# Eight-core hybrid decoder trunk: wider token-major projections, a reordered gating loop, and a last norm shared with GpSimd

## The chip, the cores and the metric

The kernel runs on all 8 cores of one Trainium2 chip. Each core computes one of the 8 sequences of the batch and exchanges nothing with the others. The metric is the device time of the slowest core in microseconds (us), lower being better. A core has TensorE (PE, matmuls), VectorE (DVE), ScalarE (ACT), GpSimd (POOL) and the queue engine SP, which only issues DMAs here.

## The reference, cut to what matters

```python
for layer in range(4):                                  # D = 1024, S = 2048, batch 8
    h = rmsnorm(x, g_norm[layer])
    a_u, a_v, a_gate, q, k, v, b_gate, gate_logits = split(h @ w_in[layer])
    v_n = rmsnorm(gelu(a_v), g_v)                       # over the 1024 channels of a token
    mixed[g] = tril(w_s[g]) @ v_n[chunk of 128, g] + b_s[g]      # 8 groups g of 128 channels
    y_a = gelu(a_u) * mixed * silu(a_gate)
    y_b = dilated_attention(q, k, v) * silu(b_gate)     # 16 heads of 64, three dilations
    g_a, g_b = sigmoid(gate_logits)
    x = x + (g_a * (y_a @ w_proj_a) + g_b * (y_b @ w_proj_b)) @ w_out
return rmsnorm(x, g_final)                              # fp32
```

## The kernel before

A core keeps the residual `XT` (fp32) and the normed input `HT` (bf16) channel-major in SBUF: 8 tiles of 128 channels (`ct`) by 2048 tokens, the tokens being worked on as four blocks `s` of 512. There is no scheduler. Each engine has one program written out by hand (`tensor_program`, `scalar_program`, `vector_program`, `gpsimd_program`, `sync_program`), executed in the order of its text, and the engines meet at semaphores alone: `begin` makes TensorE wait until the last use of a PSUM bank was evacuated (`evac`), `end` signals that a group is done (`pe`).

Weights come as chunks of 1024 x 256 through four slots of `W`, converted from fp32 to bf16 by DMAs that GpSimd issues (L1168). `acquire` waits for the next slot, `release` frees one for a later chunk. One layer runs on TensorE in this order:

- `v_rows`: attention's V, token-major, in 32 groups. A group gives 128 tokens by 512 channels: the stationary operand is a slice of `HT`, the moving one the weights. The 512 columns are two chunks of 256, so that a group is 16 matmuls of 256 columns (2 chunks x 8 `ct`).
- attention (heads, scores, products), the branch's gate `bg`, and the merge `mb`.
- `av`: the gMLP branch's V, token-major, 32 groups of the same form; ACT takes the gelu and the sum of squares, DVE multiplies by the gain.
- the gating loop, called a2 here: for each of 8 channel groups g, `a2_u` makes U(g), four projections of 8 matmuls of 512 columns in banks 0 to 3; `a2_g` makes the gate G(g), four such projections in banks 4 to 7; `a2_m` makes the mixing M(g), 4 x 4 matmuls of 128 columns, again in banks 0 to 3. The order is U(0) G(0), then U(g+1) M(g) G(g+1). M(g, s) goes into the bank that U(g+1, s) has just used, so it waits for ACT's gelu of U(g+1, s). DVE's order is g(0), then m(g), g(g+1): m(g) is 4 additions of the bias and 4 products of mixing and U, g(g) is 4 pairs of products of gate and U (L1070, L1075).
- the merge `ma`: four gate-logit groups for n=0, then `ya_ready`, which waits for DVE's last products of M(7), then the products with `w_pa`.
- the output projection `wo` (`out_group`), whose sums DVE adds to `XT` (L837), and in it the statistics of the next norm: ACT squares `XT` (`squares`), TensorE sums the squares over channels with a matrix of ones (`stats`), DVE scales them (`variance`, L846), ACT makes Ln and Exp (`rstd`).

After the last layer the final norm is in place: `norm(NL, s)` is 8 DVE instructions (L863), one for each `ct`, each reading `XT` and `RSTD` from SBUF. SP then sends `XT` out in 16 DMAs of two tiles each (L1236), in the order of s. The tail of DVE's program is

```python
for n in range(8):
    out_group(3, n)
    if n == 1: norm(NL, 1)
    if n == 3: variance(NL, 2)
    if n == 5: norm(NL, 2, 0, 4)
norm(NL, 2, 4, 8); variance(NL, 3); norm(NL, 3)
```

GpSimd computes nothing in this kernel. It issues the weight DMAs and then has finished.

Of the kernel before, what the change touches and what calls it, by code (L numbers as in the profile page):

```python
# [29 lines left out]
class Mem:  # L30


    def __init__(self, nc):
        self.arena = nc.alloc_sbuf_tensor("arena", [128, 212480 // 2], BF16)
        self.top = 0
        self.XT = self.new([8, S], F32)
        self.HT = self.new([8, S], BF16)
        vy = self.top
        self.VY = self.new([8, S], BF16)
        self.VN = self.VY.rearrange("p g (c f) -> p g c f", c=16)  # L40
        r = self.top
# [12 lines left out]
        self.GF = self.at(self.top - 256, [8], F32)
        self.TRI = self.new([128], F32)
        self.DIST = self.new([TABLE], F16)
        self.MULT = self.new([TABLE], BF16)
        self.ONES = self.new([128], BF16)
        t = self.top
        self.SQ = [[self.at(vy + (i * 8 + ct) * 1024, [512], BF16) for ct in range(8)] for i in range(2)]  # L60
        self.RSTD = [self.at(vy + 16384 + i * 2048, [512], F32) for i in range(4)]
        self.VST = [self.at(t + i * 1536, [4, 192], BF16) for i in range(6)]
        self.PT = [self.at(t + i * 2048, [2, 512], BF16) for i in range(NPT)]
        self.DD = [self.at(o, [512], F32) for o in (t + 12288, r + 38912)]
        self.MK = [self.at(t + 14336 + i * 2304, [2, TABLE], BF16) for i in range(2)]
        self.RAW = [self.at(o, [512], F32) for o in (r, r + 2048, r + 8192, r + 10240, r + 31744, r + 33792, r + 35840, t + 14336)]
        self.WSM = self.at(t + 10752, [8, 128], BF16)
        self.BSR = self.at(t + 12800, [8, 128], F32)
        self.T1 = [self.at(t + i * 1024, [512], BF16) for i in range(4)]
        self.GG = [self.at(t + i * 2048, [512], F32) for i in range(4)]  # L70
        self.SSQ = self.at(t + 8192, [2, 16], F32)
        self.JUNK = self.at(t + 8704, [512], BF16)
        self.UU = [self.at(t + i * 4096, [S], BF16) for i in range(2)]
        self.SGT = [self.at(t + 8704 + i * 1024, [512], BF16) for i in range(2)]
        self.GVB = self.at(r + 32768, [1024], F32)
        self.WST = self.at(r + 36864, [8, 128], F32)
# [140 lines left out]
def tensor_program(eng, m, ps, sem, v, n_chunks):  # L217
    state = dict(chunk=0)
# [11 lines left out]
    def end(key, ins):  # L230
        ins.then_inc(sem["pe"], 1)
        v.groups += 1
        v.done[key] = v.groups

    def mm(out, lhsT, rhs, start, stop):
        return eng.matmul(out, lhsT=lhsT, rhs=rhs, start=start, stop=stop, skip_group_check=True)  # L236

    def acquire():
        i = state["chunk"]
        state["chunk"] += 1  # L240
        eng.wait_ge(sem["w"][i % NSLOT], 16 * (i // NSLOT + 1))
        return m.W[i % NSLOT]

    def release(n=1):
        v.freed += [v.groups] * n

# [18 lines left out]
        bankset[0] = 4 - b  # L265
        return b

    v_weights = []

    def v_rows(l, n0, n1):  # L270

        for n in range(n0, n1):
            half, i = v_group(l, n)
            if n == 0 or n == (8 if l else 4):
                v_weights[2 * half:2 * half + 2] = [acquire(), acquire()]
            if half == 0 and i % 4 == 0:
# [3 lines left out]
            for j in range(2):  # L280
                for ct in range(8):
                    ins = mm(ps[bank][:, j * 256:(j + 1) * 256], m.HT[:, ct, i * 128:(i + 1) * 128],
                             v_weights[2 * half + j][:, ct, :], ct == 0, ct == 7)
            end(("v", l, half, i), ins)
            if n in (19 if l else 23, 31):
                release(2)

# [9 lines left out]
    for l in range(NL):  # L297
# [186 lines left out]
        merge("mb", yb_ready)  # L484

        for hb in range(2):
            wv = [acquire(), acquire()]
            for i in range(16):
                bank = 4 + i % 4
                begin(("av", l, hb, i), bank)  # L490
                for j in range(2):
                    for ct in range(8):
                        ins = mm(ps[bank][:, j * 256:(j + 1) * 256], m.HT[:, ct, i * 128:(i + 1) * 128],
                                 wv[j][:, ct, :], ct == 0, ct == 7)
                end(("av", l, hb, i), ins)
            release(2)

        a2w = {}
# [1 line left out]
        def a2_weight(kind, g):  # L500
            if g % 2 == 0:
                a2w[kind] = acquire()
            return a2w[kind]
# [5 lines left out]
            if g % 2:  # L509
                release()  # L510

        def a2_g(g):
            w = a2_weight("g", g)
            for s in range(4):
                project(("g", l, g, s), 4 + s, w, (g % 2) * 128, s)
            if g % 2:
                release()

        def a2_m(g):
# [8 lines left out]
                end(("m", l, g, s), ins)  # L528

        a2_u(0)  # L530
        a2_g(0)
        for g in range(8):
            if g < 7:
                a2_u(g + 1)
            a2_m(g)
            if g < 7:
                a2_g(g + 1)
        bankset[0] = 4

        def ya_ready():  # L540
# [294 lines left out]
def vector_program(eng, m, ps, sem, v):  # L835
# [72 lines left out]
    for l in range(NL):  # L908
# [216 lines left out]
        if l + 1 < NL:  # L1125
            out_rows(1, 0)
            variance(l + 1, 0)
            variance(l + 1, 1)
            out_rows(1, 1)
            norm(l + 1, 0)  # L1130
            out_rows(1, 2)
            norm(l + 1, 1)
            out_rows(1, 3)
            v_rows(l + 1, 0, 2)
            variance(l + 1, 2)
            variance(l + 1, 3)
            v_rows(l + 1, 2, 6)
            norm(l + 1, 2)
            v_rows(l + 1, 6, 10)
            norm(l + 1, 3)  # L1140
            v_rows(l + 1, 10, 32)
        else:
            for n in range(8):
                out_group(2, n)
                if n == 3:
                    variance(NL, 0)
                    variance(NL, 1)
                if n == 5:
                    norm(NL, 0)
            for n in range(8):  # L1150
                out_group(3, n)
                if n == 1:
                    norm(NL, 1)
                if n == 3:
                    variance(NL, 2)
                if n == 5:
                    norm(NL, 2, 0, 4)
            norm(NL, 2, 4, 8)
            variance(NL, 3)
            norm(NL, 3)  # L1160


def gpsimd_program(eng, m, sem, v, d, chunks):

    for i, w in enumerate(chunks):
        if i >= NSLOT:
            eng.wait_ge(sem["pe"], v.freed[i - NSLOT])
        eng.dma_start(out=m.W[i % NSLOT], in_=w.rearrange("(kt p) f -> p kt f", p=128)).then_inc(sem["w"][i % NSLOT], 16)  # L1168
        if i == NSLOT - 1:
            eng.dma_start(out=m.DIST, in_=d["dist"]).then_inc(sem["tables"], 16)  # L1170
            eng.dma_start(out=m.MULT, in_=d["mult"]).then_inc(sem["tables"], 16)


def sync_program(eng, m, sem, v, d):
# [57 lines left out]

    for i in range(16):
        s, c0 = i // 4, i % 4 * 2
        eng.wait_ge(sem["ht"], (NL * 4 + s) * 8 + c0 + 2)
        eng.dma_start(out=blocks(d["out"], c0, c0 + 2, s),  # L1236
                      in_=m.XT[:, c0:c0 + 2, s * 512:(s + 1) * 512]).then_inc(sem["os"][i % 8], 16)
    for i in range(8):
# [16 lines left out]
def build():  # L1255
# [28 lines left out]
    with contextlib.ExitStack() as st:  # L1284
        one = lambda name: st.enter_context(nc.semaphore(name))
        sem = {name: one(name) for name in (
            "pe", "const", "gn", "ones", "lnv", "rstd", "ht", "wst", "wsm", "mixed", "gvb", "silu", "bsr", "vones", "vl2", "mkx", "mk", "tables",
            "masked", "lnd", "dd", "yb", "ssq0", "ssq", "vsum", "vvar", "vln", "vrstd", "vn", "tanh", "ug", "m")}
        for name, n in (("evac", 8), ("w", NSLOT), ("sq", 2), ("xs", 8), ("vst", 6), ("vl0", 4), ("vl1", 4), ("os", 8)):
            sem[name] = [one("%s%d" % (name, i)) for i in range(n)]  # L1290
        block = st.enter_context(nc.Block())
# [50 lines left out]
```

## Time and profile before

| what | value |
|---|---|
| median of 3 runs | 3195.51 us (3194.38 to 3199.26) |
| the profiled execution, its own time | 3196.52 us |
| its span on the slowest core (core 0) | 3195.0 us |
| spans of the 8 cores | 3184.7 to 3195.0 us |
| PE busy (matmuls) | 3112.8 us, 97% |
| DVE, ACT, POOL busy | 1718.3 (54%), 1470.4 (46%), 183.7 us (6%) |
| chain that ended last | PE 94% |
| mean granted TensorE clock | 0.997 to 0.999 of full |

The span is the time from a core's first instruction to its last. A busy PE is not one at its peak: the matmul records overlap and their ends are modelled, so the pace of TensorE is best read from the distance of equal events, such as the evacuations of successive groups. POOL's busy time is that of issuing DMAs.

### The profile page before, as it was taken

To read this page: it belongs to the slowest core of one execution; us is meant where nothing else is said; L and a number is where in the kernel's file an instruction comes from. 1 tells how busy PE (TensorE), PEld (TensorE's weight loads), DVE (VectorE), ACT (ScalarE), POOL (GpSimd) and SP (SyncE) were. 2 spreads that over 40 slices of the span, in tenths; PEclk is the share of its full clock that TensorE was granted. 3 is DMA by queue.
4 is the path that set the end of the run, shared out by engine and by line. 5 is a ranking of instruction groups with operands and counts; after the bars stand their busy time and mean duration, and the time that the engine had idled before them with its cause. 6 is when DMAs were issued, how large, how long until landed. Compare 5 with 4: busy or idle time off the path is not lost.

```text
span 3195.0 us, 65885 instructions; the slowest of 8 cores (3184.7 to 3195.0 us)
## 1 busy us (share of the span) xinstructions
PE 3112.8 (97%) x24267; PEld 1788.1 (56%) x24608; DVE 1718.3 (54%) x2781; ACT 1470.4 (46%) x2317; POOL 183.7 (6%) x214
## 2 busy tenths in 40 slices
PE   6999999999999999999999999999999999999998
PEld 4666447444766645744476664664447665465443
DVE  4588324643568822564357872257344886236635
ACT  3488416322268832631227872353132886244213
POOL 0000000000000000000000000000010000000000
PEclk9999999999999999999999999999999999999999
DMA  7645233324554533322455542233345444233236
GB/s 186 122 90 99 47 40 41 40 32 55 105 113 86 97 53 40 41 31 36 60 118 102 102 92 29 39 41 41 40 60 137 90 102 79 34 41 41 27 40 145
DMA packets 414532, 224.85 MB, mean 70 GB/s; under 512 B 174736, under 2 KB 404496, under 8 KB 414224
## 3 DMA queue, kind: packets, MB, share of 16 engines
q0 software_dynamic: 216608, 109.36, 27.0%
q1 hardware_dynamic: 197616, 111.26, 12.5%
q8 instruction: 208, 3.41, 0.4%
q14 instruction: 100, 0.82, 0.1%
HBM read 296.37 MB, written 33.55 MB: 103 GB/s over the span
## 4 chain that ended last, share of the span: by engine, by line
PE 94%; DVE 2%; issue 2%; DMA 2%; ACT 1%; DVEq 0%; POOL 0%; ACTq 0%; SPq 0%; POOLq 0%
PE ps L236 94%; DVE arena L863 1%; DMA arena<-w_in 1%; ACT arena L596 1%; DVE arena L837 0%; DMA arena<-x 0%; POOL arena L1168 0%; DVEq L1284 0%; DVE arena L846 0%; DVEq L857 0%; DVEq L854 0%; ACTq L600 0%; ACTq L793 0%; SPq L1187 0%; DVEq L841 0%
## 5 line engine op out<-in xcount | busy, mean ns | idle before, releaser
L236 PE MATMUL ps<-arena 128*128 128x512 bf16 (+5 forms) x24267 | 3112.8, 292 | 69.9 <-ACT arena L596 37.6
L236 PEld LDWEIGHTS ps<-arena 128*128 128x128 bf16 (+1 forms) x24608 | 1788.1, 101 | 1394.3 <-issue 122.9
L596 ACT ACTIVATE arena<-ps 128x512 bf16<-128x512 f32 (+4 forms) x1600 | 1096.3, 706 | 1436.8 <-PE ps L236 1386.9
L837 DVE TENSOR_TENSOR arena<-ps,arena 128x512 bf16<-128x512 f32 (+2 forms) x768 | 518.6, 688 | 758.7 <-PE ps L236 712.1
L837 DVE TENSOR_TENSOR arena<-arena 128x1024 bf16<-128x1024 bf16 (+4 forms) x1000 | 581.9, 592 | 322.1 <-ACT arena L596 297.9
L596 ACT ACTIVATE arena<-arena 128x512 bf16<-128x512 f32 (+2 forms) x432 | 258.6, 626 | 172.7 <-DVE arena L837 127.5
L1168 POOL DMA_DIRECT2D arena<-w_in x144 | 126.4, 880 | 1920.4 <-PE ps L236 1919.5
L837 DVE TENSOR_TENSOR ps<-ps,arena 128x512 f32<-128x512 f32 x128 | 79.8, 692 | 130.5 <-PE ps L236 130.5
L863 DVE SCALAR_TENSOR_TENSOR arena<-arena 128x512 bf16<-128x512 f32 (+1 forms) x160 | 108.0, 746 | 5.3 <-ACT arena L596 5.3
L913 DVE CAST arena<-ps 128x512 bf16<-128x512 f32 x128 | 88.3, 690 | 39.6 <-PE ps L236 37.7
L881 DVE CAST arena<-ps 128x512 bf16<-128x512 f32 x64 | 43.9, 687 | 113.4 <-PE ps L236 110.3
L916 DVE CAST arena<-ps 128x512 bf16<-128x512 f32 x128 | 88.3, 690 | 23.9 <-PE ps L236 20.3
L1075 DVE SCALAR_TENSOR_TENSOR arena<-arena 128x512 bf16<-128x512 bf16 x128 | 88.6, 692 | 13.4
L1070 DVE SCALAR_TENSOR_TENSOR arena<-arena,ps 128x512 bf16<-128x512 bf16 x128 | 87.1, 680 | 0.0
L779 ACT ACTIVATE arena<-arena 128x512 bf16<-128x512 f32 x128 | 80.7, 631 | 12.1 <-ACT arena L596 0.4
L596 ACT ACT_TABLE_LOAD x29 | 37.2, 1283 | 94.2 <-DVE arena L837 33.2
L1168 POOL DMA_DIRECT2D arena<-w_o x32 | 28.0, 878 | 300.3 <-PE ps L236 300.3
L846 DVE TENSOR_SCALAR arena<-ps 128x512 f32<-128x512 f32 x20 | 13.8, 691 | 49.6 <-PE ps L236 49.6
L1168 POOL DMA_DIRECT2D arena<-w_pa x16 | 14.0, 877 | 382.5 <-PE ps L236 382.5
L1168 POOL DMA_DIRECT2D arena<-w_pb x16 | 14.0, 876 | 360.5 <-PE ps L236 360.5
L1061 DVE TENSOR_SCALAR arena<-arena 128x1024 bf16<-128x1024 bf16 x64 | 25.7, 481 | 8.3 <-ACT arena L596 8.3
L965 DVE COPY arena<-ps 128x512 f32<-128x512 f32 x32 | 22.1, 691 | 6.9 <-PE ps L236 6.3
(11 smaller groups left out, 34.0 us busy)
## 6 DMA issues: line engine op xcount, KB each, us to landing
arena<-w_in POOLq DMA_DIRECT2D x144, 512.0 KB, 7.2
arena<-vd SPq DMA_DIRECT2D x256, 192.0 KB, 3.9
vd<-arena SPq DMA_DIRECT2D x128, 192.0 KB, 2.0
arena<-w_o POOLq DMA_DIRECT2D x32, 512.0 KB, 6.8
arena<-vd SPq DMA_DIRECT2D x32, 384.0 KB, 6.4
arena<-x SPq DMA_DIRECT2D x8, 1024.0 KB, 12.3
arena<-w_pb POOLq DMA_DIRECT2D x16, 512.0 KB, 5.8
arena<-w_pa POOLq DMA_DIRECT2D x16, 512.0 KB, 5.8
```

The source lines that it names most:

```text
L236: return eng.matmul(out, lhsT=lhsT, rhs=rhs, start=start, stop=stop, skip_group_check=True)
L596: return eng.activation(out=out, in_=in_, func=func, scale=scale)
L779: eng.activation(out=m.JUNK, in_=gg, func=AF.Square, scale=1.0, accum_out=m.SSQ[:, hb, i:i + 1]).then_inc(sem["ssq"], 1)
L837: return eng.tensor_tensor(out=out, in0=a, in1=b, op=op)
L863: eng.scalar_tensor_tensor(out=out, in0=x, scalar=g, in1=m.RSTD[s], op0=ALU.mult, op1=ALU.mult).then_inc(sem["ht"], 1)
L881: eng.tensor_copy(out=m.VST[n % 6].rearrange("p a (h c) -> p a h c", h=3)[:, :, 0:3:2, :], in_=ps[bank][:, :].rearrange("p (a h c) -> p a ...
L913: eng.tensor_copy(out=m.QT[hp % 2][:, s * 512:(s + 1) * 512].rearrange("p (r m) -> p r m", r=16), in_=ps[bank].rearrange("p (m r) -> p r m ...
L916: eng.tensor_copy(out=m.KT[hp % 2][:, s * 512:(s + 1) * 512], in_=ps[bank]).then_inc(sem["evac"][bank], 1)
L1061: eng.tensor_scalar(out=m.VN[:, :, c, :], in0=m.VN[:, :, c, :], scalar1=m.SSQ[:, 0, c:c + 1], scalar2=None, op0=ALU.mult).then_inc(sem["vn ...
L1070: eng.scalar_tensor_tensor(out=sg, in0=sg, scalar=1.0, in1=ps[bank][:, :], op0=ALU.add, op1=ALU.mult).then_inc(sem["evac"][bank], 1)
L1075: eng.scalar_tensor_tensor(out=uu, in0=uu, scalar=0.5, in1=sg, op0=ALU.mult, op1=ALU.mult).then_inc(sem["ug"], 1)
L1168: eng.dma_start(out=m.W[i % NSLOT], in_=w.rearrange("(kt p) f -> p kt f", p=128)).then_inc(sem["w"][i % NSLOT], 16)
```

## The change

There are three parts.

1. `WW` lays pairs of weight slots over each other as [2, 8, 256]. `acquire_two` waits for both slots of a pair, and `token_rows` makes a token-major group as 8 matmuls whose moving operand is 512 columns (two runs of 256), in place of 16 matmuls of 256. Both `v_rows` and `av` use it: 64 groups in each of 4 layers.
2. In a2 the first projection of G(g+1), that of s=0, is put between U(g+1) and M(g). The other three stay behind M(g).
3. In the final norm GpSimd takes all 8 tiles of s=2 and the last tile (ct=7) of s=3. As written, each tile is two instructions with a semaphore between them: `tensor_tensor` by `RSTD`, `tensor_scalar` by the gain. DVE loses the 8 tiles of s=2 and one of s=3. SP's DMAs wait for the new semaphore `last` where GpSimd made a tile.

```diff
+        self.WW = [self.at(w + i * 32 * WCOLS, [2, 8, WCOLS], BF16) for i in range(NSLOT // 2)]
...
+    def token_rows(bank, i, w):
+
+        for ct in range(8):
+            ins = mm(ps[bank].rearrange("p (j f) -> p j f", j=2), m.HT[:, ct, i * 128:(i + 1) * 128], w[:, :, ct, :],
+                     ct == 0, ct == 7)
+        return ins
...
         a2_u(0)
-        a2_g(0)
+        a2_g(0, 0, 4)
         for g in range(8):
             if g < 7:
                 a2_u(g + 1)
+                a2_g(g + 1, 0, 1)
             a2_m(g)
             if g < 7:
-                a2_g(g + 1)
+                a2_g(g + 1, 1, 4)
...
                 if n == 3:
                     variance(NL, 2)
-                if n == 5:
-                    norm(NL, 2, 0, 4)
-            norm(NL, 2, 4, 8)
             variance(NL, 3)
-            norm(NL, 3)
+            norm(NL, 3, 0, 7)
...
+    eng.wait_ge(sem["const"], 2 * 16)
+    n = 0
+    for s, c0, c1 in ((2, 0, 8), (3, 7, 8)):
+
+        eng.wait_ge(sem["rstd"], NL * 4 + s + 1)
+        for ct in range(c0, c1):
+            k = ("wo", NL - 1, s, ct)
+            eng.wait_ge(sem["evac"][v.bank[k]], v.evac[k])
+            x = m.XT[:, ct, s * 512:(s + 1) * 512]
+            eng.tensor_tensor(out=x, in0=x, in1=m.RSTD[s], op=ALU.mult).then_inc(sem["scaled"], 1)
+            n += 1
+            eng.wait_ge(sem["scaled"], n)
+            eng.tensor_scalar(out=x, in0=x, scalar1=m.GF[:, ct:ct + 1], scalar2=None, op0=ALU.mult).then_inc(sem["last"], 1)
...
+        if s == 2:
+            eng.wait_ge(sem["last"], c0 + 2)
+        elif s == 3 and c0 == 6:
+            eng.wait_ge(sem["ht"], (NL * 4 + 2) * 8 + 7)
+            eng.wait_ge(sem["last"], 9)
+        else:
+            eng.wait_ge(sem["ht"], (NL * 4 + min(s, 2)) * 8 + c0 + 2)
```

TensorE, first layer, the end of U(1), then M(0) and G(1), as issued before (semaphores waited for in brackets; `evac0` is bank 0's evacuation):

```order
L236 MATMUL ps<-arena 128x512 [waits evac3]
L236 MATMUL ps<-arena 128x512 x7
L236 MATMUL ps<-arena 128x128 [waits vn,wsm,evac0]
L236 MATMUL ps<-arena 128x128 x3
L236 MATMUL ps<-arena 128x128 [waits evac1]
L236 MATMUL ps<-arena 128x128 x3
L236 MATMUL ps<-arena 128x128 [waits evac2]
L236 MATMUL ps<-arena 128x128 x3
L236 MATMUL ps<-arena 128x128 [waits evac3]
L236 MATMUL ps<-arena 128x128 x3
L236 MATMUL ps<-arena 128x512 [waits evac4]
L236 MATMUL ps<-arena 128x512 x7
```

and now:

```order
L238 MATMUL ps<-arena 128x512 x7
L238 MATMUL ps<-arena 128x512 [waits evac4]
L238 MATMUL ps<-arena 128x512 x7
L238 MATMUL ps<-arena 128x128 [waits vn,wsm,evac0]
L238 MATMUL ps<-arena 128x128 x3
L238 MATMUL ps<-arena 128x128 [waits evac1]
L238 MATMUL ps<-arena 128x128 x3
L238 MATMUL ps<-arena 128x128 [waits evac2]
L238 MATMUL ps<-arena 128x128 x3
L238 MATMUL ps<-arena 128x128 [waits evac3]
L238 MATMUL ps<-arena 128x128 x3
L238 MATMUL ps<-arena 128x512 [waits evac5]
```

The projection that waits for bank 4 (`evac4`), G(1) for s=0, now stands ahead of the four mixing groups.

DVE, the end of its program before (L846 is the variance, L863 the norm):

```order
L837 TENSOR_TENSOR arena<-ps,arena 128x512 [waits pe] x2
L863 SCALAR_TENSOR_TENSOR arena<-arena 128x512 [waits rstd,evac2]
L863 SCALAR_TENSOR_TENSOR arena<-arena 128x512 [waits evac3]
L863 SCALAR_TENSOR_TENSOR arena<-arena 128x512 [waits evac4]
L863 SCALAR_TENSOR_TENSOR arena<-arena 128x512 [waits evac5]
L846 TENSOR_SCALAR arena<-ps 128x512 [waits pe]
L863 SCALAR_TENSOR_TENSOR arena<-arena 128x512 [waits rstd,evac0]
L863 SCALAR_TENSOR_TENSOR arena<-arena 128x512 [waits evac1]
L863 SCALAR_TENSOR_TENSOR arena<-arena 128x512 [waits evac2]
```

and now (L855 and L872 are the same two lines):

```order
L846 TENSOR_TENSOR arena<-ps,arena 128x512 [waits pe] x2
L855 TENSOR_SCALAR arena<-ps 128x512 [waits pe]
L846 TENSOR_TENSOR arena<-ps,arena 128x512 [waits pe] x4
L855 TENSOR_SCALAR arena<-ps 128x512 [waits pe]
L872 SCALAR_TENSOR_TENSOR arena<-arena 128x512 [waits rstd,evac0]
L872 SCALAR_TENSOR_TENSOR arena<-arena 128x512 [waits evac1]
L872 SCALAR_TENSOR_TENSOR arena<-arena 128x512 [waits evac2]
```

The eight norm instructions of s=2 are gone from the sums and from ahead of the last variance; seven of the norm of s=3 follow it.

GpSimd, after its last weight DMAs, now:

```order
L1174 DMA arena<-w_o 128x8x256 [waits pe] x8
L1188 TENSOR_TENSOR arena<-arena 128x512 [waits const,rstd,evac4]
L1191 TENSOR_SCALAR arena<-arena 128x512 [waits scaled]
L1188 TENSOR_TENSOR arena<-arena 128x512 [waits evac5]
L1191 TENSOR_SCALAR arena<-arena 128x512 [waits scaled]
```

Such pairs follow for all 8 tiles of s=2, and one more for s=3. SP's sixteen output DMAs, all of which waited for `ht` (DVE's norm), are now:

```order
L1251 DMA arena<-w_s 128x1024
L1262 DMA out<-arena 128x2x512 [waits ht] x8
L1262 DMA out<-arena 128x2x512 [waits last] x4
L1262 DMA out<-arena 128x2x512 [waits ht] x3
L1262 DMA out<-arena 128x2x512 [waits ht,last]
```

The last four wait behind the four of s=2 on SP's queue.

## Rows read from the trace of the kernel before

**Rows 1.** The page: busy time by engine (part 1), the chain (part 4).
```profile
PE 3112.8 (97%) x24267; PEld 1788.1 (56%) x24608; DVE 1718.3 (54%) x2781; ACT 1470.4 (46%) x2317; POOL 183.7 (6%) x214
PE 94%; DVE 2%; issue 2%; DMA 2%; ACT 1%; DVEq 0%; POOL 0%; ACTq 0%; SPq 0%; POOLq 0%
```

**Rows 2.** Timeline of DVE in av (start, duration, instruction, [idle before <- releaser]).
```profile
526.78 0.69 DVE L837 TENSOR_TENSOR arena<-arena 128x512 bf16<-128x512 f32 x1 [1.05 <-ACT arena L596]
...
537.26 0.69 DVE L837 TENSOR_TENSOR arena<-arena 128x512 bf16<-128x512 f32 x1 [1.06 <-ACT arena L596]
```

**Rows 3.** Timeline of ACT in a2, the gelus of U(2).
```profile
568.99 0.60 ACT L596 ACTIVATE arena<-ps 128x512 bf16<-128x512 f32 x1 [1.13 <-PE ps L236]
...
574.17 0.60 ACT L596 ACTIVATE arena<-ps 128x512 bf16<-128x512 f32 x1 [1.13 <-PE ps L236]
```

**Rows 4.** Timeline of PE, first layer, first projections of attention.
```profile
102.81 17.43 PE L236 MATMUL ps<-arena 128*128 128x512 bf16 x79 [4.31 <-DMA arena<-w_in]
```

**Rows 5.** Timeline of PE in a2: M(0, 3), M(1, 3), M(2, 3).
```profile
559.82 14.87 PE L236 MATMUL ps<-arena 128*128 128x128 bf16 x78 [0.22 <-ACT arena L596]
574.91 15.00 PE L236 MATMUL ps<-arena 128*128 128x128 bf16 x79 [0.22 <-ACT arena L596]
590.13 10.10 PE L236 MATMUL ps<-arena 128*128 128x128 bf16 x48 [0.22 <-ACT arena L596]
```

**Rows 6.** Groups by line and form: the mixing's matmuls (busy, mean ns | idle before <- releasers).
```profile
L236 PE MATMUL ps<-arena 128*128 128x128 bf16 x3264 | 248.8, 219 | 7.0 <-ACT arena L596 6.3 <-issue 0.7
```

**Rows 7.** Timeline, end of a2 and start of the merge, first layer.
```profile
650.14 2.49 DVE L837 TENSOR_TENSOR ps<-ps,arena 128x512 f32<-128x512 f32 x4 [4.71 <-PE ps L236]
650.70 39.48 PE L236 MATMUL ps<-arena 128*128 128x128 bf16 x193 [0.22 <-ACT arena L596]
662.90 2.48 DVE L837 TENSOR_TENSOR arena<-ps,arena 128x512 bf16<-128x512 f32 x4
665.46 1.28 ACT L596 ACT_TABLE_LOAD   x1 [6.71 <-DVE arena L837]
665.60 24.30 PEld L236 LDWEIGHTS ps<-arena 128*128 128x128 bf16 x114 [0.30 <-issue]
667.63 0.69 DVE L837 TENSOR_TENSOR arena<-ps,arena 128x512 bf16<-128x512 f32 x1 [2.25 <-PE ps L236]
```

**Rows 8.** Chain of waits around M(6, 3).
```profile
649.96 0.61 ACT arena L596
650.57 0.14 issue
650.70 0.38 PE ps L236 x4
```

**Rows 9.** Stretches (PE, PEld, DVE, ACT, POOL busy, PEclk = granted clock).
```profile
14.00:18.00 4.00, 2.14 (x4) 0.42 (x4) 0.57 (x1) 2.19 (x4) 0.00 (x0) 1.00 1.26 148
98.00:102.80 4.80, 0.50 (x5) 0.33 (x4) 0.00 (x0) 1.74 (x3) 1.75 (x2) 0.80 0.77 201
102.80:106.00 3.20, 3.19 (x8) 1.22 (x8) 0.00 (x0) 0.00 (x0) 0.00 (x0) 0.50 1.10 106
```

**Rows 10.** Timeline of the tail.
```profile
3177.46 2.74 DVE L863 SCALAR_TENSOR_TENSOR arena<-arena 128x512 f32<-128x512 f32 x4 [0.42 <-ACT arena L596]
3181.31 2.73 DVE L863 SCALAR_TENSOR_TENSOR arena<-arena 128x512 f32<-128x512 f32 x4
3182.32 0.38 PE L236 MATMUL ps<-arena 128*128 128x512 bf16 x1 [0.22 <-ACT arena L596]
3183.96 0.69 DVE L846 TENSOR_SCALAR arena<-ps 128x512 f32<-128x512 f32 x1
3186.26 5.39 DVE L863 SCALAR_TENSOR_TENSOR arena<-arena 128x512 f32<-128x512 f32 x8 [1.61 <-ACT arena L596]
```

**Rows 11.** Groups by form: DVE products of 128x1024 f32, and one-input products.
```profile
L837 DVE TENSOR_TENSOR arena<-arena 128x1024 bf16<-128x1024 f32 x4 | 4.9, 1215 | 0.0
L846 DVE TENSOR_SCALAR arena<-ps 128x512 f32<-128x512 f32 x20 | 13.8, 691 | 49.6 <-PE ps L236 49.6
```

More of the change, by code:

```diff
@@ L49, in __init__ @@
         self.M = self.at(r, [8, S], BF16)
+        w = self.top
         self.W = [self.new([8, WCOLS], BF16) for _ in range(NSLOT)]
+        self.WW = [self.at(w + i * 32 * WCOLS, [2, 8, WCOLS], BF16) for i in range(NSLOT // 2)]
         self.GN = self.new([NL * 8], F32)
@@ L242, in acquire, with acquire_two @@
         return m.W[i % NSLOT]
+    def acquire_two():
+        i = state["chunk"] % NSLOT
+        acquire()
+        acquire()
+        return m.WW[i // 2]
+    def token_rows(bank, i, w):
[3 more added lines that the diff above has]
+        return ins
     def release(n=1):
@@ L266, in next_banks @@
         return b
-    v_weights = []
+    v_weights = {}
     def v_rows(l, n0, n1):
@@ L274, in v_rows @@
             if n == 0 or n == (8 if l else 4):
-                v_weights[2 * half:2 * half + 2] = [acquire(), acquire()]
+                v_weights[half] = acquire_two()
             if half == 0 and i % 4 == 0:
@@ L279, in v_rows @@
             begin(("v", l, half, i), bank)
[L280 to L284, printed above, removed]
+            end(("v", l, half, i), token_rows(bank, i, v_weights[half]))
             if n in (19 if l else 23, 31):
@@ L486, in tensor_program @@
         for hb in range(2):
-            wv = [acquire(), acquire()]
+            wv = acquire_two()
             for i in range(16):
@@ L490, in tensor_program @@
                 begin(("av", l, hb, i), bank)
[L491 to L495, printed above, removed]
+                end(("av", l, hb, i), token_rows(bank, i, wv))
             release(2)
@@ L510, in a2_u, with a2_g @@
                 release()
-        def a2_g(g):
-            w = a2_weight("g", g)
-            for s in range(4):
+        def a2_g(g, s0, s1):
+            w = a2_weight("g", g) if s0 == 0 else a2w["g"]
+            for s in range(s0, s1):
                 project(("g", l, g, s), 4 + s, w, (g % 2) * 128, s)
-            if g % 2:
+            if g % 2 and s1 == 4:
                 release()
@@ L1234, in sync_program @@
         s, c0 = i // 4, i % 4 * 2
-        eng.wait_ge(sem["ht"], (NL * 4 + s) * 8 + c0 + 2)
+        if s == 2:
[5 more added lines that the diff above has]
+            eng.wait_ge(sem["ht"], (NL * 4 + min(s, 2)) * 8 + c0 + 2)
         eng.dma_start(out=blocks(d["out"], c0, c0 + 2, s),
@@ L1287, in build @@
             "pe", "const", "gn", "ones", "lnv", "rstd", "ht", "wst", "wsm", "mixed", "gvb", "silu", "bsr", "vones", "vl2", "mkx", "mk", "tables",
-            "masked", "lnd", "dd", "yb", "ssq0", "ssq", "vsum", "vvar", "vln", "vrstd", "vn", "tanh", "ug", "m")}
+            "masked", "lnd", "dd", "last", "scaled", "yb", "ssq0", "ssq", "vsum", "vvar", "vln", "vrstd", "vn", "tanh", "ug", "m")}
         for name, n in (("evac", 8), ("w", NSLOT), ("sq", 2), ("xs", 8), ("vst", 6), ("vl0", 4), ("vl1", 4), ("os", 8)):
```

## The prediction

> **What bounds the kernel.** I read the page first. Matmuls are busy 97% of the span and the chain of waits that ended last lies on PE for 94% [rows 1]. So a change counts if it shortens the stream of matmuls, removes or adds a wait of TensorE, or touches the last few microseconds, where TensorE has finished. DVE is busy about half the time, but that is an average: it decides at two places below, the end of a2 and the tail. Next I read the pace of TensorE in av and in a2 from equal events on DVE and ACT, then the timeline and the chain around one M(g), then the end of a2, and last the tail. One bound for all that follows: 0.2% of this kernel, 6.4 us, is about what a measurement can tell from no change.
>
> **Part 1, the wide token-major groups.** In av, DVE's products follow each other by (537.26 - 526.78)/6 = 1.747 us a group of 16 matmuls; the idle time before each ends at ACT, which itself follows TensorE, and ACT and DVE are idle between groups [rows 2]. A projection of 8 matmuls of 512 columns takes (574.17 - 568.99)/3 = 1.727 us [rows 3]. Both stream 4096 columns; the difference, 0.020 us, is what eight more matmuls cost. The new group has the second form, so I give it the second price. There are 4 x (32 + 32) = 256 groups. The last 8 of the first layer's V are followed by 4.31 us in which TensorE waits for attention's weights, whose slots were freed at an earlier group [rows 4]; what these 8 save only lengthens that wait. So 248 x 0.020 = **5.0 us saved**. Bounds: below, nothing (if the two runs of 256 in the moving operand cost what the second matmul did); above, 256 x 0.022 = 5.6, the 0.022 from the rounding of the two rows. No wait is added: the old code also acquired both chunks first.
>
> **Part 2, a gate projection between U and M.** The idle time of PE before M(g, 3) reads 0.22 us [rows 5], but a modelled end hides part of it. The true loss is the period less the work. The period is 574.91 - 559.82 = 15.09 us; eight projections are 8 x 1.727 = 13.81, so M and its stall take 1.28. M alone I get from the end of a2, where M(7) has no U ahead of it: from M(6, 3) at 650.70 to the first projection with w_pa at 665.60 [rows 7] there are 14.90 us for eight projections, M(6, 3) and M(7): 14.90 - 13.81 = 1.09 for five quarters of an M, so 0.87 us for one. The stall is then 1.28 - 0.87 = about 0.4 us. By the whole-kernel row it occurs 6.3/0.22 = 28 times, 7 a layer [rows 6]. Its cause is in the chain: ACT's gelu of U(7, 3) ends at 650.57 and M(6, 3) starts 0.14 later [rows 8]. With a projection of 1.73 us between them that gelu, 0.61 long, is done long before. Gross gain: 28 x 0.4 = 11 us.
>
> Most of it is given back at the end of a2. DVE's work from M(6) on is one unbroken run: additions from 650.14, products, the gate pairs of g=7, additions and products of M(7), to 662.90 + 2.48 = 665.38, which is 15.24 us without a gap [rows 7]. TensorE's work from M(6) to `ya_ready` fills the same time: its first projection with w_pa starts at 665.60, just 0.2 after DVE ended. The change starts DVE's run one projection later relative to U(7), 1.73 us, and takes only six earlier stalls off the time before it. So DVE ends at 665.38 + 1.73 - 6 x 0.4 = 664.7 and TensorE goes on 0.14 later, at 664.85; it could have gone on at 665.60 - 7 x 0.4 = 662.8. What is late next is DVE: TensorE now waits about 2.0 us at `ya_ready`, and the gain is 665.60 - 664.85 = 0.75 us a layer, **3.0 us in all**. Bounds: 11 (DVE's run shortens somewhere) and a loss of 1 (the chain also waits for ACT's tanh). ACT's table load behind the last product moves with it and stays beside the projection.
>
> A wait of 2.0 us can lower TensorE's clock. After an idle 4.80 us stretch with the 4.31 wait the granted clock was 0.80, and 0.50 in the next 3.2 us; in the stretch with the 2.27 us wait, 14 to 18 us, it was 1.00 [rows 9]. The new wait is on the side of the second, so I charge nothing.
>
> **Part 3, the tail.** DVE loses 2.74 + 2.73 us of norm of s=2 and one instruction of s=3 [rows 10]. The first lies in slack while TensorE still runs. The second stood ahead of the last variance: the last statistics matmul starts at 3182.32 but the variance only at 3183.96. Without it the last two sums are done by 3180, ACT squares at once, the last matmul ends about 3181.2, the variance starts at 3181.3, and seven norm instructions of 5.39/8 = 0.67 run from 3181.3 + 2.3 = 3183.6 to 3188.3, 3.3 us before the old 3191.65. That would be the gain if GpSimd kept up.
>
> It does not. GpSimd can begin s=2 when DVE could, at 3177.4 [rows 10], and has nine tiles of two instructions. No row shows such an instruction on GpSimd. The nearest rows are DVE's: a one-input pass of 512 costs 0.69, a product of two SBUF tensors of twice the length 1.215 [rows 11]. From below I price both at 0.69; from above both at 1.22. I take 1.22 for the product with RSTD, because it reads twice as much as the other, and 0.69 for the gain; with two handoffs of 0.14 [rows 8] that is 2.2 us a tile (1.66 and 2.7 at the ends). Nine tiles: 3177.4 + 19.8 = 3197.2. In that time DVE's seven norm instructions read SBUF too; if the two engines exclude each other they cost GpSimd up to 7 x 0.67 = 4.7 us, if not, nothing; nothing in the trace says which and I take the middle, 2.3. End of compute 3199.5; the last output lands 3.35 after (3191.65 to 3195.0, the span's end), 3202.9. That is **8 us lost**, bounded by 0.7 (1.66 a tile, no exclusion) and 15 (2.7 and 4.7). SP's last three DMAs now queue behind s=2's, but the one for GpSimd's last tile is later than all of them.
>
> The Trainium skill, GPSIMD Engine Reference, § 3.1, gives 4497 ns for a product of two fp32 tensors of 2048 elements; scaled to 512, an estimate, 1.12 us and an overhead, which would leave the sum where it is. The same page, § 4.1, says elementwise work belongs on VectorE; that speaks against this part, and no row here can test it.
>
> **The sum.** -5.0 - 3.0 + 8.0 = 0.0 us. Against the profiled execution's 3196.52 that is 3196.5 (its span of 3195.0 stays, with 1.5 around it); the median of the runs stands 1.0 lower, so I forecast **3195.5 us**, no difference that can be measured. This is the likeliest case, at 0.45.
>
> **The rivals.**
> - *GpSimd and DVE exclude each other fully* (0.20). For it: DVE's norm reads two SBUF tensors, as GpSimd's product does. Against: nothing measured. GpSimd is delayed by 4.7 rather than 2.3, which gives 3195.5 + 2.4 = 3197.9. The skill's page SBUF - State Buffer, § Who interferes with whom, has this as a rule: a VectorE instruction with two SBUF inputs contends with a GpSimd one that reads SBUF, and the loser waits out the whole instruction. By that rule the time is this rival's.
> - *GpSimd is slow enough to decide, on the slower side* (0.14). The place is the nine tiles, the price the upper bound: 2.7 a tile and full exclusion, a tail of +15: 3195.5 - 8.0 + 15 = 3202.5. With full exclusion the tail is 9t - 9.5 for a tile of t us (3177.4 + 9t + 4.7 + 3.35 - 3195.0), so it decides, at over 14.4, from t = 2.66 on. For it: an overhead of each instruction that no row shows. Against: both instructions would have to cost what DVE pays for twice the elements.
> - *GpSimd is as fast as DVE* (0.07). The tail loses 0.7: 3195.5 - 8.0 + 0.7 = 3188.2, faster.
> - *The stalls of M are saved whole* (0.06): 11 in place of 3, 3187.5, faster. For it the 28 stalls; against it DVE's gapless run, which ends 0.2 before TensorE needs it.
> - *The 512-column groups do not save* (0.05): the first part does not do what it says: + 5.0, 3200.5.
> - *The clock falls at `ya_ready`* (0.03): at half clock for about 5 us behind each of the four waits as behind the 4.31 us one, 2.5 us each, 3195.5 + 10 = 3205.5, slower.
>
> Faster by over 0.2%: 0.11 (the saved stalls and most of the fast GpSimd). Slower by over 0.2%: 0.15 (the slow GpSimd and the clock; no saving in part 1 beside full exclusion as well). Within: 0.74. The range that leaves out 2 in 10 runs from the fast GpSimd to the slow one, 3188.5 to 3203.
>
> **What the changed profile would show.** Right: av's products 1.727 apart, and 256-column matmuls gone; no idle PE before M(g, 3), the period of a2 14.7 us in place of 15.09; a wait of PE on DVE of about 2 us at the first projection with w_pa of each layer, clock still 1.00; two POOL lines of nine instructions, about 1.2 and 0.7 us; DVE done some microseconds before the end and the last output waiting for POOL. TensorE's last matmul about 9 us earlier and the tail 8 us longer. Wrong: a POOL tile under 1.9 or over 2.5 us, a DVE run in a2 that is not gapless, or norm instructions on DVE stretched far beyond 0.75 us, which would be the exclusion seen from the other side.

## The result

The kernel is slower by a ratio of 1.0038 (95% interval 1.0022 to 1.0054), 12 us on 3195.6 and some 5 us above the forecast range. Repeats of the old kernel lie between 3194.4 and 3199.3 us; comparable ones of the new one took 3203.3, 3208.8 and 3210.8.

The slowest of eight cores is a coarse gauge: in one execution the spans mostly differ by 6 to 17 us, in part by waits that fall differently on each core (TensorE waits 39.9 us in all on core 4 of the profiled execution below, whose span is 3192.8, and 48.8 on core 1, whose span is 3207.2). I therefore also use the **mean core**: the mean of the spans of all cores, over all executions of a comparison. In some executions the cores of a die run at a lower clock, whatever the kernel: the mean core and the traces read below leave such dies out, while a few executions with a mildly slowed die are still in the ratios.

| kernel | cores averaged | mean core, us | against before |
|---|---|---|---|
| before | 204 | 3189.8 (standard error 0.3) | |
| the change | 40 | 3198.4 (0.7) | +8.6 |

The two rows come from different comparisons. The old kernel's mean core was 3189.8 in one of the later comparisons and 3190.1 in the other, on different chips, so the +8.6 holds to about 1 us.

The profile after, of its slowest core (core 1, span 3207.2 us, own time 3208.8). The page's busy times and its chain:

```profile
PE 3127.9 (98%) x22560; PEld 1587.9 (50%) x22560; DVE 1715.0 (53%) x2772; ACT 1468.1 (46%) x2317; POOL 209.6 (7%) x232
PE 95%; DVE 2%; DMA 2%; issue 1%; POOL 1%; ACT 0%; POOLq 0%; DVEq 0%; SPq 0%; ACTq 0%
```

PE is still nearly the whole chain, against [rows 1]; what is new is POOL in it, 1%. The waits of PE, in us in total, times and longest; first the old kernel's on ACT, then the changed one's:

```profile
PE ps L236 <- ACT arena L596: 37.6, 34, 15.8
```

```profile
PE ps L238 <- ACT arena L605: 29.8, 5, 15.3
PE ps L238 <- DVE arena L846: 10.3, 7, 1.9
PE ps L238 <- issue: 4.6, 4, 2.6
PE ps L238 <- DMA arena<-w_in: 4.1, 1, 4.1
```

The 28 short waits on ACT of [rows 5, 6] are gone, and four waits of 1.9 us on DVE have come. One of them, at the end of a2 in the first layer (timeline; [rows 7] is the same place before):

```profile
652.01 2.49 DVE L846 TENSOR_TENSOR ps<-ps,arena 128x512 f32<-128x512 f32 x4 [4.26 <-PE ps L238]
...
664.76 2.47 DVE L846 TENSOR_TENSOR arena<-ps,arena 128x512 bf16<-128x512 f32 x4
667.31 1.28 ACT L605 ACT_TABLE_LOAD   x1 [6.96 <-DVE arena L846]
...
667.49 7.71 PE L238 MATMUL ps<-arena 128*128 128x512 bf16 x35 [1.94 <-DVE arena L846]
```

DVE's run from M(6) to the last product takes 15.22 us (652.01 to 667.23), as before, and PE starts 0.26 behind it. The granted clock (the column ahead of the last two) stays at full behind this wait:

```profile
667.50:669.00 1.50, 1.50 (x8) 0.67 (x9) 0.00 (x0) 1.49 (x2) 0.00 (x0) 1.00 0.02 5
669.00:671.00 2.00, 2.00 (x11) 0.94 (x10) 1.11 (x2) 1.68 (x4) 0.00 (x0) 1.00 0.00 0
```

The period of a2, from one of ACT's gelus to the same one a group later, is 580.92 - 566.21 = 14.71 us, the 14.7 of the forecast.

The tail, on the timeline; to be held against [rows 10]:

```profile
3173.59 1.27 POOL L1188 TENSOR_TENSOR arena<-arena 128x512 f32<-128x512 f32 x1 [29.63 <-ACT arena L605]
...
3175.04 1.56 POOL L1191 TENSOR_SCALAR arena<-arena 128x512 f32<-128x512 f32 x1 [0.18 <-POOL arena L1188]
...
3177.07 0.38 PE L238 MATMUL ps<-arena 128*128 128x512 bf16 x1 [0.21 <-ACT arena L605]
...
3179.86 8.34 DVE L872 SCALAR_TENSOR_TENSOR arena<-arena 128x512 f32<-128x512 f32 x7 [1.62 <-ACT arena L605]
...
3182.75 1.48 POOL L1188 TENSOR_TENSOR arena<-arena 128x512 f32<-128x512 f32 x1
3184.40 1.81 POOL L1191 TENSOR_SCALAR arena<-arena 128x512 f32<-128x512 f32 x1 [0.17 <-POOL arena L1188]
...
3199.91 1.56 POOL L1191 TENSOR_SCALAR arena<-arena 128x512 f32<-128x512 f32 x1 [0.17 <-POOL arena L1188]
```

GpSimd works from 3173.59 to 3201.47. A tile costs 2.96 us (3192.56 to the next at 3195.52 on the same timeline), 3.43 while DVE's norm of s=3 runs. DVE's seven norm instructions take 8.34 us in place of 7 x 0.67 = 4.7; their durations here are 0.74 at least, 1.17 in the median and 1.75 at most (minimum, median and maximum in ns):

```profile
L872 DVE SCALAR_TENSOR_TENSOR arena<-arena x7: 739/1172/1745, 3179.9 to 3186.5; 128x512 f32<-128x512 f32 x7
```

And after GpSimd's last instruction 5.7 us pass, not 3.35. The stretches of that time (us; busy PE, PEld, DVE, ACT, POOL; granted clock, DMA share, GB/s) say why:

```profile
3195.00:3198.00 3.00, 0.00 (x0) 0.00 (x0) 0.00 (x0) 0.00 (x0) 2.83 (x3) 0.50 0.00 0
...
3200.00:3202.00 2.00, 0.00 (x0) 0.00 (x0) 0.00 (x0) 0.00 (x0) 1.47 (x1) 0.50 1.01 375
3202.00:3204.00 2.00, 0.00 (x0) 0.00 (x0) 0.00 (x0) 0.00 (x0) 0.00 (x0) 0.50 1.03 383
3204.00:3206.00 2.00, 0.00 (x0) 0.00 (x0) 0.00 (x0) 0.00 (x0) 0.00 (x0) 0.50 1.02 382
```

For three microseconds nothing is sent, though DVE's tiles of s=3 have been ready since 3188; from 3200 on the DMA engines are busy throughout, at 375 to 383 GB/s. SP's queue is in order: the three pairs of s=3 stood behind the last pair of s=2.

From the start of the last matmul to the end of the span there are 30.2 us on the average of the cores of this execution, where the old kernel has 12.8. The last matmul comes at 3168.3 on the average, before at 3176.6.

### The profile page after: what moved, and what is told of

It is laid out like the page before. It is cut to its first block, busy times and chain, and to the rows that moved or that the text cites. A ratio compares the mean times of both kernels' runs of the same rounds, so it can differ in the third digit from the quotient of the medians.

```text
span 3207.2 us, 62150 instructions; the slowest of 8 cores (3192.8 to 3207.2 us)
## 1 busy us (share of the span) xinstructions
PE 3127.9 (98%) x22560; PEld 1587.9 (50%) x22560; DVE 1715.0 (53%) x2772; ACT 1468.1 (46%) x2317; POOL 209.6 (7%) x232
## 4 chain that ended last, share of the span: by engine, by line
PE 95%; DVE 2%; DMA 2%; issue 1%; POOL 1%; ACT 0%; POOLq 0%; DVEq 0%; SPq 0%; ACTq 0%
PE ps L238 95%; DMA arena<-w_in 1%; DVE arena L872 1%; DVE arena L846 1%; DMA arena<-x 0%; POOL arena L1188 0%; POOL arena L1191 0%; DVE ps L846 0%; ACT arena L605 0%; POOL arena L1174 0%; POOLq L1310 0%; DVEq L866 0%; SPq L1207 0%; DVEq L1098 0%; DVEq L863 0%
## 5 line engine op out<-in xcount | busy, mean ns | idle before, releaser
L238 PE MATMUL ps<-arena 128*128 128x512 bf16 (+4 forms) x22560 | 3127.9, 305 | 49.5 <-ACT arena L605 29.8
L238 PEld LDWEIGHTS ps<-arena 128*128 128x128 bf16 (+1 forms) x22560 | 1587.9, 102 | 1589.2 <-issue 124.3
L846 DVE TENSOR_TENSOR arena<-ps,arena 128x512 bf16<-128x512 f32 (+2 forms) x768 | 518.3, 687 | 761.4 <-PE ps L238 714.1
L846 DVE TENSOR_TENSOR arena<-arena 128x1024 bf16<-128x1024 bf16 (+4 forms) x1000 | 581.1, 591 | 320.8 <-ACT arena L605 296.5
L846 DVE TENSOR_TENSOR ps<-ps,arena 128x512 f32<-128x512 f32 x128 | 79.7, 691 | 128.0 <-PE ps L238 128.0
L872 DVE SCALAR_TENSOR_TENSOR arena<-arena 128x512 bf16<-128x512 f32 (+1 forms) x151 | 105.4, 767 | 4.8 <-ACT arena L605 4.8
L855 DVE TENSOR_SCALAR arena<-ps 128x512 f32<-128x512 f32 x20 | 13.8, 691 | 50.5 <-PE ps L238 50.5
L974 DVE COPY arena<-ps 128x512 f32<-128x512 f32 x32 | 22.1, 690 | 6.5 <-PE ps L238 6.1
```

Of the source, the lines that this page charges most:

```text
L846: return eng.tensor_tensor(out=out, in0=a, in1=b, op=op)
L872: eng.scalar_tensor_tensor(out=out, in0=x, scalar=g, in1=m.RSTD[s], op0=ALU.mult, op1=ALU.mult).then_inc(sem["ht"], 1)
```

## The experiments

**Taking the change apart.** Four kernels were compared with the old one on one chip. Where part 3 is undone, DVE's tail and SP's waits are as before; where part 1 is undone, `token_rows` is

```diff
-        for ct in range(8):
-            ins = mm(ps[bank].rearrange("p (j f) -> p j f", j=2), ..., w[:, :, ct, :], ct == 0, ct == 7)
+        for j in range(2):
+            for ct in range(8):
+                ins = mm(ps[bank][:, j * 256:(j + 1) * 256], ..., w[:, j, ct, :], ct == 0, ct == 7)
```

and where part 2 is undone, the loop is

```diff
                 a2_u(g + 1)
-                a2_g(g + 1, 0, 1)
             a2_m(g)
             if g < 7:
-                a2_g(g + 1, 1, 4)
+                a2_g(g + 1, 0, 4)
```

Parts 1 and 2: 

> Parts 1 and 2 of the change without part 3 (the last norm is DVE's again). Theory T (parts 1 and 2 save 8 us on TensorE, the whole loss is the tail): 8 us less than before, 3187.5 us, and 12.7 us from the last matmul to the end as before. Rival R (parts 1 and 2 save little on the slowest core, the tail costs about 12): within 3 us of before.

Part 3: 

> Part 3 alone. T: the tail from the last matmul to the end is 30 us in place of 12.7, the last matmul is 1.1 us earlier, so 16 us more than before, 3211.5 us. R: about 12 us more, 3207.5.

Part 1: 

> Part 1 alone (wide token-major groups). T: 248 groups save 0.020 us each, 5.0 us less than before, 3190.5; av's products on DVE 1.727 us apart. R (the moving operand in two runs costs what the second matmul did): no difference, products still 1.747 apart.

Part 2: 

> Part 2 alone (one gate group between U and M). T: the 28 stalls ahead of M(g, 3) go, 11 us, but TensorE waits about 2 us for DVE at the first projection with w_pa in each of 4 layers: 3.0 us less than before, 3192.5. R1 (stalls saved whole): 11 less, no such wait. R2 (the wait gives everything back): no difference.

| kernel | ratio to before, 95% interval | mean core (standard error) | against 3189.8 |
|---|---|---|---|
| parts 1 and 2 | 0.9963 (0.9922 to 1.0003) | 3182.2 (0.4) | -7.6 |
| part 3 alone | 1.0036 (1.0013 to 1.0060) | 3205.6 (0.4) | +15.8 |
| part 1 alone | 0.9972 (0.9949 to 0.9996) | 3185.4 (0.5) | -4.4 |
| part 2 alone | 0.9976 (0.9950 to 1.0002) | 3187.9 (0.5) | -1.9 |

Theory T holds: the whole loss is part 3, and parts 1 and 2 save their 8 us. (The ratio of slowest cores alone could not have said this: its interval for parts 1 and 2 reaches 1.) The sum of the three, -4.4 - 1.9 + 15.8 = +9.5, is the change's +8.6 within the errors. Part 3 alone has 30.2 us from the last matmul to the end. Parts 1 and 2 have 13.6 on the average of the cores of their profiled execution, where T expected the old 12.7; the old kernel's average is 12.8. On some cores the last output lands up to 5.4 us behind DVE's last instruction, before at most 3.9; why stays open.

With part 1 alone, av's products on DVE stand (535.90 - 520.36)/9 = 1.727 apart, against 1.747 in [rows 2]:

```profile
520.36 0.69 DVE L845 TENSOR_TENSOR arena<-arena 128x512 bf16<-128x512 f32 x1 [1.03 <-ACT arena L604]
...
535.90 0.69 DVE L845 TENSOR_TENSOR arena<-arena 128x512 bf16<-128x512 f32 x1 [1.03 <-ACT arena L604]
```

So the two runs of 256 in the moving operand cost nothing against one of 512. For part 2 a gauge inside one layer is sharper than the span: from ACT's table load at the start of av to the one at the start of the merge, on core 1, there are 659.28 - 478.56 = 180.72 us before, 664.16 - 484.03 = 180.13 with part 2, 657.92 - 477.84 = 180.08 with part 1 and 659.10 - 479.62 = 179.48 with both. The other cores give the same to 0.02 us, but for two cores of the old kernel with 181.04. Part 1 gives 0.64 for the 32 groups of av, 0.020 each. Part 2 gives 0.6 us a layer, 2.4 in all; 0.75 was forecast.

**Why part 2 gives so little.**

> Parts 1 and 2, but M(6) keeps its old place right behind U(7), with all of G(7) after it. Theory T (DVE's gapless run from M(6) on decides at ya_ready): the 1.9 us wait of PE on DVE at each first projection with w_pa goes, one stall of 0.4 comes back a layer, so 4 x 1.65 = 6.6 us less than parts 1 and 2 in their old form, a mean core of 3175.6. Rival (the wait has another cause, as the clock or ACT's table load): no difference, 3182.2.

In the loop (part 3 is undone beside it, as above):

```diff
+            first = 1 if g < 6 else 0
             if g < 7:
                 a2_u(g + 1)
-                a2_g(g + 1, 0, 1)
+                if first:
+                    a2_g(g + 1, 0, 1)
             a2_m(g)
             if g < 7:
-                a2_g(g + 1, 1, 4)
+                a2_g(g + 1, first, 4)
```

The mean core is 3176.0 (0.5), 14.1 less than the old kernel's 3190.1 of that comparison and 6.2 less than parts 1 and 2 in their old form, measured in the comparison before (6.5 when each is held against its own old kernel); the ratio of the slowest cores is 0.9956 (0.9943 to 0.9968). In the layer's gauge 654.68 - 476.93 = 177.75 us remain, 1.73 less than 179.48: one projection. The waits of PE (here on core 4, its slowest):

```profile
PE ps L238 <- ACT arena L607: 33.1, 10, 16.8
...
PE ps L238 <- DVE arena L848: 2.5, 3, 1.1
```

The four waits of 1.9 us are gone and DVE's three short ones of the layer boundaries stay. So theory T holds: it was DVE's run from M(6), started one projection later. Against part 1 alone the seven projections in front of the mixing gave 2.4 to 3.2 us; six of them give 9.4 (3185.4 - 3176.0), which is 24 stalls of about the forecast's 0.4.

**The transfers behind GpSimd.**

> The whole change, but SP sends DVE's three pairs of tiles of s=3 right after the first pair of s=2, ahead of the pairs that GpSimd makes late. Theory Q (the last outputs pile up behind GpSimd's eighth tile in SP's queue, five transfers of 512 KB at 380 GB/s): from GpSimd's last instruction to the end 3.4 us in place of 5.7, the mean core 2.4 us shorter than with the change, 3196.0. Rival (the last transfer takes that long by itself): no difference.

```diff
-    for i in range(16):
+    for i in (0, 1, 2, 3, 4, 5, 6, 7, 8, 12, 13, 14, 9, 10, 11, 15):
         s, c0 = i // 4, i % 4 * 2
```

Mean core 3196.0 (0.4), 2.4 (0.8) less than with the change, which was measured in the first comparison; the average from the last matmul to the end falls from 30.2 to 27.8. On core 1 GpSimd's last instruction ends at 3195.16 + 1.56 = 3196.72 and the span at 3199.9, 3.2 later:

```profile
3195.16 1.56 POOL L1191 TENSOR_SCALAR arena<-arena 128x512 f32<-128x512 f32 x1 [0.17 <-POOL arena L1188]
```

The ratio is still 1.0019 (1.0009 to 1.0029). Theory Q is right, and it is 2.4 us of the loss.

**What GpSimd's second product costs.** The three kernels that follow rest on the trace of one execution each. The first leaves the final gain out of GpSimd's nine tiles, so that its output is not the kernel's.

> The whole change, but GpSimd's second product is by the constant 1.0 in place of the gain read from SBUF (the final gain is left out for GpSimd's nine tiles). Theory P (the scalar operand read from SBUF is what makes it cost 1.56 us): the instruction falls to about 0.7, the end comes 7 us earlier. Rival (a one-input product of 512 fp32 costs GpSimd this much anyway): still 1.56.

```diff
-            eng.tensor_scalar(out=x, in0=x, scalar1=m.GF[:, ct:ct + 1], scalar2=None, op0=ALU.mult)
+            eng.tensor_scalar(out=x, in0=x, scalar1=1.0, scalar2=None, op0=ALU.mult)
```

```profile
3187.55 1.49 POOL L1191 TENSOR_SCALAR arena<-arena 128x512 f32<-128x512 f32 x1 [0.16 <-POOL arena L1188]
3189.00 1.26 POOL L1188 TENSOR_TENSOR arena<-arena 128x512 f32<-128x512 f32 x1
```

Theory P fell: 1.49 with a constant, 1.56 with the gain from SBUF. The operand is worth 0.07.

> The whole change, but GpSimd's second product is a tensor_tensor by the gain broadcast along the tokens. Theory (a one-input tensor_scalar is simply the dearer instruction on GpSimd, 1.56 against 1.26): the second product takes 1.26 and nine tiles 2.7 us less. Rival (it is the gain's operand that costs): 1.5 or more.

```diff
-            eng.tensor_scalar(out=x, in0=x, scalar1=m.GF[:, ct:ct + 1], scalar2=None, op0=ALU.mult)
+            eng.tensor_tensor(out=x, in0=x, in1=m.GF[:, ct:ct + 1].broadcast_to([128, 512]), op=ALU.mult)
```

```profile
L872 DVE SCALAR_TENSOR_TENSOR arena<-arena x7: 1521/1542/1746, 3167.8 to 3177.1; 128x512 f32<-128x512 f32 x7
```

```profile
3167.76 10.88 DVE L872 SCALAR_TENSOR_TENSOR arena<-arena 128x512 f32<-128x512 f32 x7 [1.62 <-ACT arena L605]
...
3174.94 1.70 POOL L1188 TENSOR_TENSOR arena<-arena 128x512 f32<-128x512 f32 x1
...
3182.30 1.04 POOL L1191 TENSOR_TENSOR arena<-arena 128x512 f32<-128x512 f32 x1
```

The same product as a `tensor_tensor` takes 1.04, less even than the 1.26 expected: the one-input instruction is the dearer one. But DVE pays: its seven norm instructions now take 10.88 us, 1.54 in the median, and GpSimd's product with RSTD 1.70 beside them. All in all there are 27.6 us from the last matmul to the end in place of 30.2, 2.6 less.

**Do the two engines delay each other?**

> The whole change, but DVE's norm of s=3 waits until GpSimd has made all 8 tiles of s=2, so that the two engines hardly overlap. Theory C (they delay each other, by 0.2 to 0.3 us an instruction on GpSimd and 0.5 on DVE): the eight tiles take 8 x 2.95 = 23.6 us with no long ones among them, and most norm instructions 0.67 apart. Rival (the long instructions have another cause, as the output DMAs): long ones stay where they were.

```diff
             variance(NL, 3)
+            eng.wait_ge(sem["last"], 8)
             norm(NL, 3, 0, 7)
```

```profile
L872 DVE SCALAR_TENSOR_TENSOR arena<-arena x7: 737/739/1532, 3190.9 to 3196.1; 128x512 f32<-128x512 f32 x7
```

```profile
3184.75 1.26 POOL L1189 TENSOR_TENSOR arena<-arena 128x512 f32<-128x512 f32 x1
3186.18 1.56 POOL L1192 TENSOR_SCALAR arena<-arena 128x512 f32<-128x512 f32 x1 [0.17 <-POOL arena L1189]
...
3192.10 1.81 POOL L1192 TENSOR_SCALAR arena<-arena 128x512 f32<-128x512 f32 x1 [0.17 <-POOL arena L1189]
```

All eight tiles are 2.96 apart, 1.26 and 1.56 with no exception; the only long instruction, 1.81, is the last one, beside which DVE's norm has now moved. DVE's median is 0.739 us. Output DMAs run beside these short instructions too (share 0.28, 105 to 107 GB/s, from 3172 to 3182), so they are not the cause. Theory C holds: the long instructions go where the other engine works. The nine tiles take 26.97 us here and 27.88 with the change, so the overlap costs GpSimd about 1.2 (0.25 is still in the 26.97) and DVE 8.34 - 4.7 = 3.6, which nobody waits for.

**A version without the loss.**

> The same as with M(6) in its old place, and in the tail DVE makes tiles 0 to 5 of s=2 in the three gaps it has (two each: after the sixth sum of s=3, before the last variance, behind it) and GpSimd makes only tiles 6 and 7, done before DVE's norm of s=3 begins. Theory T: DVE's norm of s=3 starts 2.8 us after the last matmul in place of 3.9 and is not stretched, the last matmul is 1.1 earlier, 2.3 us less than without, a mean core of 3173.3, 16.5 less than before. Rival (GpSimd at work still stretches DVE's tail): as without, 3175.6.

In the tail (the loop is as above, and SP's waits follow the new makers of the tiles):

```diff
                 if n == 3:
                     variance(NL, 2)
+                if n == 5:
+                    norm(NL, 2, 0, 2)
+            norm(NL, 2, 2, 4)
             variance(NL, 3)
-            norm(NL, 3, 0, 7)
+            norm(NL, 2, 4, 6)
+            norm(NL, 3)
...
-    for s, c0, c1 in ((2, 0, 8), (3, 7, 8)):
+    for s, c0, c1 in ((2, 6, 8),):
```

> The same without GpSimd: DVE makes tiles 0, 1, then 2, 3 before the last variance and 4 to 7 behind it. T: 1.2 us worse than with GpSimd's two tiles, 3174.5, since two of the four tiles find no gap. Rival (GpSimd's two tiles cost as much as they take off): the same or better than with it.

The version with two tiles on GpSimd gives a mean core of 3177.3 (0.3) and a ratio of 0.9970 (0.9947 to 0.9992); that without GpSimd 3175.7 (0.5) and 0.9954 (0.9940 to 0.9968). T fell in both: neither is measurably better than 3176.0 with the old tail. For the second the rival came true; the first is even 1.7 above its rival's 3175.6. The timeline of the first, and below it the same pair of DVE in the second, show a part of how:

```profile
3159.51 2.95 DVE L874 SCALAR_TENSOR_TENSOR arena<-arena 128x512 f32<-128x512 f32 x2 [0.42 <-ACT arena L607]
3159.55 1.27 POOL L1194 TENSOR_TENSOR arena<-arena 128x512 f32<-128x512 f32 x1 [29.64 <-ACT arena L607]
...
3162.39 1.27 DVE L848 TENSOR_TENSOR arena<-ps,arena 128x512 f32<-128x512 f32 x2
```

```profile
3165.56 1.42 DVE L874 SCALAR_TENSOR_TENSOR arena<-arena 128x512 f32<-128x512 f32 x2 [0.42 <-ACT arena L607]
```

RSTD of s=2 is ready for both engines at once, so that GpSimd's first product stretches DVE's first pair from 1.4 to 2.95 us, the last two sums wait for that pair, and the last matmul waits for them. From the start of that pair to the start of the norm of s=3 there are 8.41 us, with the old tail 8.80: 0.4 saved where 2.3 were expected. The rest was lost behind DVE. From its last instruction to the end of the span there are 5.5 us on the average of the cores, 3.6 with the old tail: the outputs of s=2 are let go later and stand ahead of those of s=3 (on core 1 the DMA engines are busy throughout from 3171 to 3177, at 365 and 382 GB/s). -0.4 + 1.8 is the 1.3 us (0.6) by which the mean core is worse. No run separates the two terms. The best kernels here are the two without GpSimd: parts 1 and 2, with M(6) left in its place.

## Why the prediction was wrong

The forecast was 3195.5 us, no measurable difference, in a range of 3188.5 to 3203; the ratio puts the changed kernel at 3207.7.

**The size of part 1 was right**, 5.0 forecast and 4.4 with an error of 0.5 measured; the pace of 1.727 us is the forecast one.

**Part 2 was right in its mechanism, in its sign and nearly in its size.** The prediction had the stalls gone, DVE's gapless run late next, and a wait of about 2.0 us at each first projection with w_pa; it is 1.94 by the trace, and 0.6 a layer is left where 0.75 was said. The clock's rival fell: the granted clock behind the wait is 1.00, and parts 1 and 2 together, which have the same four waits, saved their 7.6 us.

**Part 3 is where it failed**, the third step, "the tail", put at 8 us and bounded by 15; alone it cost 15.8 (0.5). Its frame was right: the last matmul comes earlier, the norm of s=3 is ready early, and GpSimd and the last output set the end. The prediction lets the last matmul end at 3181.2, so it starts 0.38 earlier, at 3180.8. From there to the end the prediction has 3202.9 - 3180.8 = 22.1 us, and the profile 3207.2 - 3177.07 = 30.1. The 8.0 us between them are three terms:

- *The price of GpSimd's second product.* "0.69 for the gain" was DVE's. It is 1.56, and the constant alone explains 0.07 of it. The first product came out (1.22 said, 1.26 found), but by luck: 1.22 was DVE's price for twice the length, taken because two inputs should cost more than one, and on GpSimd the instruction with one tensor input is the dearer one. A tile is 2.96 with its handoffs, not 2.2: 9 x 0.76 = 6.8 us. This lies above the upper bound of 2.7 as well, since the bound too was an instruction of DVE, at twice the length. The rival on the slower side had its threshold at 2.66 a tile, under full exclusion; the price alone has passed that.
- *The exclusion.* 2.3 us taken, 1.2 found: GpSimd's instructions become 0.22 to 0.25 longer when DVE's norm runs, not 0.67. That is -1.1.
- *The outputs.* The prediction said of SP's last three DMAs that the one for GpSimd's last tile is later than all of them, and gave their queue no time. They are let go, with the last pair of s=2 ahead of them, only 3.0 us before it, and these four of 512 KB take 5.5 us at 380 GB/s, an estimate from the stretches above. The last output lands 5.7 after GpSimd's end, not 3.35: 2.4 us.

6.8 - 1.1 + 2.4 = 8.1, less 0.1 because GpSimd started 3.5 us ahead of the last matmul and not 3.4. The forecast of no change plus 8.0 for these terms, and 0.4 that parts 1 and 2 saved less, is what the mean core shows, +8.6 (0.8). The slowest core's +12 has an interval of 7 to 17 and says no more. Two signs that the prediction had named for being wrong both came: a GpSimd tile over 2.5 us, and DVE's norm stretched far beyond 0.75.

The Trainium skill, GPSIMD Engine Reference, § 3.1, gives its 4497 ns for an addition of two fp32 tensors of 2048 elements; scaled to 512, an estimate, that is 1.12 us and an overhead, and the trace's 1.26 for the product agrees. The Trainium skill, GPSIMD Engine Reference, § 4.1, advises elementwise work for VectorE, and the runs agree: nine tiles on GpSimd cost 26.7 us against 9 x 0.67 = 6.0 on DVE. The same section calls one-input work about line rate on GpSimd; here it measured 1.49 to 1.56 for 512 elements, more than twice DVE's 0.69, and the measurement decides.

The Trainium skill, SBUF — State Buffer, § Who interferes with whom, says that a VectorE instruction with two SBUF inputs contends with a GpSimd one that reads SBUF, and calls the shared ports an exclusive lock. That the engines contend is borne out, as both become longer. That each waits out the other's whole instruction is not: in the 8.34 us of DVE's seven norm instructions GpSimd began and ended four of its own, which by themselves take 2 x 1.26 + 2 x 1.56 = 5.6 us, and 5.6 + 4.7 = 10.3 does not fit into 8.34 one behind the other.

## What to carry to other kernels

Work that is moved to another engine has the price of that engine, and a row of the old engine bounds it from neither side; when no row of the new engine exists, put the rate at which it must work to break even beside the forecast, and weigh how unsure that is. Ask where the time that an edit frees goes next: here a projection in front of the mixing removed 28 stalls, and one of its seven places, the last, gave most of it back through DVE. And of an in-order DMA queue, ask what is ready behind an entry that has become late.

## What the runs showed of the hardware

- On GpSimd `tensor_scalar` over 128x512 fp32 took 1.56 us with a scalar from SBUF and 1.49 with a constant; `tensor_tensor` took 1.26, and 1.04 where the second operand was one column broadcast.
- A DVE instruction with two SBUF operands beside GpSimd's took 1.17 us in the median with the pair `tensor_tensor`, `tensor_scalar`, and 1.54 with two `tensor_tensor`, in place of 0.74. GpSimd's became 0.22 to 0.25 longer in the first case, its product with RSTD 0.44 and its product with the gain 0.26 in the second.
- A moving operand of 512 columns in two separate runs of 256 went at the pace of a contiguous one, 1.727 us for eight matmuls.
- Output DMAs of 512 KB let go together moved at 375 to 383 GB/s in all, about 1.4 us for each.
